# RWKV-7 scan of a hybrid encoder: preparation by channel, a stacked state product, and no GpSimd in the loop

## The chip, the cores and the metric

The kernel runs on one core of one Trainium2 chip, as one program. The metric is the device time of one execution in microseconds (us). The kernel before has a median of 3509.16 us over three runs (3502.91 to 3512.4). The profile is of one further execution, of 3521.26 us.

## The reference, cut to what matters

One encoder layer over two sequences (512 and 1024 tokens, each with the same 16 meta tokens ahead of it). Half of the width is an RWKV-7 group of 8 heads of 64, run forward and backward in time; the other half is attention. The scan, for each head and direction, is

```
kk = k * k_k per head, divided by its norm
k_dir = k * (1 + (a - 1) * k_a)
sa = S @ (-kk)
S  = S * w + outer(sa, kk * a) + outer(v, k_dir)     # w: decay by channel
o  = S @ r
bonus = sum(r * (k_dir[0] + k_dir[1]) * r_k) * v
```

Here `w` is a decay that comes from a small matrix product, a tanh and exponentials, and `a` a sigmoid of another one. Everything is float32.

## The kernel before, in words

The program is a row of stages, each with its own buffers: `project` (normalise and transpose the input), `columns` (the projection to r, k, v and the small inputs of decay and rate), `qkv`, `attend`, `scan`, `mixout`, `ffn`. The change touches `columns`, `scan` and their tables.

`columns` makes 13 blocks of 128 channels, each over all tokens: three groups of 24 products with 512 tokens on TensorE, a shift over neighbouring tokens on VectorE (`shift`), and, for the 12 blocks of r, k and v, a transpose to token-major order on TensorE (`turn`) and a copy on VectorE (`turned`), stored to memory as `rkv`.

`scan` works by chunks of 64 tokens, as a linear-algebra form of the recurrence. A unit is 128 tokens (two chunks) of one direction. Unit 0 is the meta tokens of both sequences; units 1 to 24 are 12 tiles in each direction, taking turns, so two successive units belong to different directions. Each unit passes three parts:

- prep: products with the small inputs (`logits`), tanh, a running sum of the decay over the chunk (`cum`, with the sum of a whole chunk in `sum`), exponentials on ScalarE (`decay`), products that weigh r, k and kk with them (`tilde` on VectorE; `kkr`, `unit`, `weigh`, `pair` on GpSimd), transposes of four arrays to channel-major order (`turnK`, `turnB`: eight and eight), the products within a chunk (`gram0`, `gram1`), masks, the start of the inverse (`first`, on GpSimd), and `dv`.
- level: the inverse of a triangular matrix by five doublings, each with a product `y`, a mask, a product `t`, an add and a transpose; `x0` is the transpose on VectorE with which level 1 begins.
- back: for both chunks in turn `carry` (the state's share), `u`, `solve`, `U`, `state` (what the chunk adds to the state), `H` (the add on VectorE, the decay of the state on GpSimd), and then `emit` and `out`.

What sets the order is a table of due times: `scan_order` gives every step of unit u the time u plus an offset (prep from u - 1.4 on, level from u, back from u + 1.6) and sorts them. Each engine goes through this one list, and issues in its order what is its own. So an engine does, in one period, prep of unit u, levels 1 and 2 of unit u - 1, levels 3 to 5 of unit u - 2, and back of unit u - 3. An engine that waits in its list holds up everything behind it. Engines wait for each other by counting semaphores; all prep products share three banks of PSUM in turn (`claim`, `taken`, `evicted`).

The lines that matter in the profile: `y` is L1556, `t` L1565, `turnK`/`turnB` L1523, `gram` L1532, `carry` L1600, `solve` L1571, `state` L1578 and L1583, `emit` L1619, `dv` L1544, `logits` L1508, `cum` L1512, `sum` L1515; on VectorE `tilde` is L1421, L1422 and L1424, `x0` L1443, a level's mask L1449 and add L1456; on GpSimd `weigh` is L1286 and L1288, `pair` L1291 and L1293. A float32 product is two instructions in the trace.

## Time and profile before

| | before |
|---|---|
| median of three runs | 3509.16 us (3502.91 to 3512.4) |
| the profiled execution | 3521.26 us, span 3519.5 us |
| TensorE busy in the span | 2968.1 us (84%) |
| VectorE busy | 1513.7 us (43%) |
| ScalarE busy | 747.2 us (21%) |
| GpSimd busy | 1002.3 us (28%) |
| `columns` | 128 to 392 us of the span |
| `scan` | 1060 to 2051 us of the span |

Read it so: the shares are means over stages with different limits, so they say little of the scan alone. For the scan one reads, stretch by stretch, what TensorE did, what it waited for, and at which of its two clocks it ran (PEclk 1.0 is 2.4 GHz, 0.5 is 1.2 GHz).

### The profile page before, as it was taken

What the parts mean: (1) busy time and instruction counts of PE and PEld (TensorE: products, weight loads), DVE (VectorE), ACT (ScalarE), POOL (GpSimd) and SP (SyncE); (2) the same over time, 40 slices, a digit from 0 to 9 for tenths busy, and PEclk for the clock granted to TensorE, in tenths of its full rate; (3) what the DMA queues carried; (4) which work ended last, traced back from release to release, by engine and by line L of the source; (5) the groups of instructions that cost most, each with busy time, mean ns of one, the idle gap of its engine ahead of it and who ended that gap; (6) DMA issues with size and microseconds to landing.
All of it is one profiled execution on the core that took longest, in us unless ns stands there. A gap on an engine that the chain in (4) does not pass through costs nothing. (4 is left out here: it accounts for less than half of the span.)

```text
span 3519.5 us, 63187 instructions
## 1 busy us (share of the span) xinstructions
PE 2968.1 (84%) x26231; PEld 2531.6 (72%) x26231; DVE 1513.7 (43%) x2442; ACT 747.2 (21%) x1266; POOL 1002.3 (28%) x637
## 2 busy tenths in 40 slices
PE   2799797999995887878878838969999967999996
PEld 1588684555554776767777826669999966999995
DVE  5234463344443455555554426632333253222324
ACT  2111111233332122222222111121212212211221
POOL 3111040000005335453443225532322322322322
PEclk9999895589985588887876759979999987999998
DMA  4122211000002011111110033342222105222210
GB/s 144 58 61 60 87 46 45 13 13 12 12 7 68 24 34 42 39 43 38 42 39 26 17 128 112 121 150 60 60 72 60 48 24 156 60 66 65 62 46 36
DMA packets 183963, 201.87 MB, mean 57 GB/s; under 512 B 13879, under 2 KB 141111, under 8 KB 183771
## 3 DMA queue, kind: packets, MB, share of 16 engines
q1 hardware_dynamic: 183770, 199.06, 18.3%
q8 instruction: 152, 2.49, 0.3%
q14 instruction: 41, 0.33, 0.0%
HBM read 155.06 MB, written 43.96 MB: 57 GB/s over the span
## 5 line engine op out<-in xcount | busy, mean ns | idle before, releaser
L2088 POOL TENSOR_TENSOR ff_w_lo<-ff_w,ff_w_hi 128x1024 fp32r<-128x1024 f32 x132 | 313.6, 2398 | 755.3 <-ACT ff_w_hi L2115 565.5
L2248 PE MATMUL ff_gu<-ff_x_hi,ff_w_hi 128*128 128x384 f32 x1408 | 472.2, 335 | 2.8 <-DVE ff_x_lo L2168 2.8
L2248 PE MATMUL ff_gu<-ff_x_hi,ff_w_lo 128*128 128x384 f32 x1408 | 471.7, 335 | 0.0
L2248 PE MATMUL ff_gu<-ff_x_lo,ff_w_hi 128*128 128x384 f32 x1408 | 471.6, 335 | 0.0
L1556 PE MATMUL sc_lb<-sc_X,sc_G 64*64 64x32 f32 x4000 | 182.8, 247 | 140.2 <-DVE sc_X L1443 138.8
L2179 DVE SCALAR_TENSOR_TENSOR ff_th<-ff_th,ff_gu 128x384 f32<-128x384 f32 x88 | 48.8, 554 | 581.1 <-ACT ff_th L2128 581.1
L1556 PEld LDWEIGHTS sc_lb<-sc_X,sc_G 64*64 64x64 f32 x4000 | 168.0, 167 | 149.4 <-DVE sc_X L1443 141.5
L2248 PEld LDWEIGHTS ff_gu<-ff_x_hi,ff_w_hi 128*128 128x128 f32 x1408 | 265.3, 188 | 4.4 <-DVE ff_x_lo L2168 3.6
L2248 PEld LDWEIGHTS ff_gu<-ff_x_hi,ff_w_lo 128*128 128x128 f32 x1408 | 265.3, 188 | 0.8
L2248 PEld LDWEIGHTS ff_gu<-ff_x_lo,ff_w_hi 128*128 128x128 f32 x1408 | 265.2, 188 | 0.0
L2193 DVE TENSOR_TENSOR ff_y<-ff_dn,ff_y 128x512 f32<-128x512 f32 x264 | 180.4, 690 | 136.5 <-PE ff_dn L2261 136.2
L935 PE MATMUL at_S<-at_kT,at_qT 64*128 64x512 f32 x320 | 210.5, 778 | 0.8 <-DVE at_qT L843 0.8
L2261 PE MATMUL ff_dn<-ff_w_hi,ff_a_lo 128*128 128x512 f32 x528 | 205.8, 390 | 0.0
L2261 PE MATMUL ff_dn<-ff_w_lo,ff_a_hi 128*128 128x512 f32 x528 | 205.8, 390 | 0.0
L2261 PE MATMUL ff_dn<-ff_w_hi,ff_a_hi 128*128 128x512 f32 x528 | 205.4, 389 | 0.0
L1565 PE MATMUL sc_lb<-sc_XT,sc_Y 64*64 64x32 f32 x4000 | 178.5, 251 | 1.9 <-DVE sc_Y L1449 1.9
L1565 PEld LDWEIGHTS sc_lb<-sc_XT,sc_Y 64*64 64x64 f32 x4000 | 167.8, 172 | 16.6 <-issue 7.9
L960 PEld LDWEIGHTS at_O<-at_kv,at_probsT 128*64 128x64 f32 x2560 | 101.0, 162 | 101.4 <-issue 66.4
L1320 POOL TENSOR_TENSOR sc_H<-sc_H,sc_WC 128x512 f32<-128x512 f32 x44 | 45.9, 1044 | 398.5 <-DVE sc_H L1475 398.5
L2128 ACT ACTIVATE ff_th<-ff_gu 128x384 f32<-128x384 f32 x88 | 43.3, 492 | 504.9 <-PE ff_gu L2248 504.9
L862 DVE TENSOR_REDUCE at_top<-at_S 128x1 f32<-128x1024 f32 (+1 forms) x96 | 100.3, 1045 | 115.8 <-PE at_S L935 114.2
L1256 POOL MEMSET sc_rk<- 128x1024 f32 x1 | 1.0, 952 | 516.8 <-POOLq L104 516.8
(251 smaller groups left out, 5800.6 us busy)
## 6 DMA issues: line engine op xcount, KB each, us to landing
ff_w<-in_w_ffn_in SPq DMA_DIRECT2D x88, 512.0 KB, 5.0
ff_w<-in_w_ffn_out SPq DMA_DIRECT2D x44, 512.0 KB, 3.7
sc_rk<-scratch_rkv SPq DMA_DIRECT2D x24, 512.0 KB, 3.4
scratch_rkv<-co_tm SPq DMA_DIRECT2D x12, 768.0 KB, 3.9
pj_x<-in_x SPq DMA_DIRECT2D x13, 512.0 KB, 3.6
co_w<-in_w_in SPq DMA_DIRECT2D x13, 512.0 KB, 4.6
scratch_scan<-sc_out SPq DMA_DIRECT2D x24, 260.0 KB, 2.1
mo_sc<-scratch_scan SPq DMA_DIRECT2D x24, 260.0 KB, 2.9
```

Source lines behind the costliest of these rows:

```text
L862: v = step.inc(nc.vector.tensor_reduce(top[:, h % 2:h % 2 + 1], S[:, h % 2].rearrange("p b c -> p (b c)")[:, 0:n * P], AX.X, ALU.max))
L935: last = nc.tensor.matmul(S[:, h % 2, b, :], qT[rows(h), q, h % 4, :], kT[rows(h), c:c + 512], start=True, stop=True)
L960: last = nc.tensor.matmul(O[c * 64:c * 64 + 64, h * HEAD:(h + 1) * HEAD], probsT[:, h % 2, at:at + P // 2], kv[:, first + k, P + g * HEAD: ...
L1320: nc.gpsimd.tensor_tensor(H[:, s], H[:, s], w, ALU.mult).then_inc(h_ok[s], 1)
L1556: last = nc.tensor.matmul(narrow(lb[half(c), s, narrow_of(h)], l), G[half(c), un.ring, c, h, half(c)], blocks(X[half(c), s, half(h)], l, s ...
L1565: last = nc.tensor.matmul(narrow(lb[half(c), s, slice(256 + 32 * h, 288 + 32 * h)], l), Y[half(c), s, l - 1, half(h)], blocks(XT[half(c), ...
L2088: nc.gpsimd.tensor_tensor(w_lo[:, q, x, :], w[:, q, x, :], w_hi[:, q, x, :].bitcast(F32), ALU.subtract).then_inc(done, 1)
L2128: nc.scalar.activation(th[:, :], gu[:, g, 0, 0:GRP], ACT.Tanh, scale=0.5).then_inc(th_done, 1)
L2179: v = step.inc(nc.vector.scalar_tensor_tensor(out=th[:, :], in0=th[:, :], scalar=1.0, in1=gu[:, g, 0, 0:GRP], op0=ALU.add, op1=ALU.mult))
L2193: nc.vector.tensor_tensor(y[:, t, c], dn[:, n % 4, :], y[:, t, c], ALU.add).then_inc(y_added, 1)
L2248: last = nc.tensor.matmul(gu[:, g, m, 0:GRP], ww[:, q, m, k * P:(k + 1) * P], xx[:, k, g * GRP:(g + 1) * GRP], start=(j == 0), stop=(j == ...
L2261: last = nc.tensor.matmul(dn[:, n % 4, :], aa[:, q, t * P:(t + 1) * P], ww[:, q, 2, c], start=(j == 0), stop=(j == len(parts) - 1))
```

## The change

In `columns`, r and k are no longer turned to token-major order. They are stored by channel (`chT`); k is turned once, multiplied with k_k and normalised there, for all tokens of a block at a time (`keys` on VectorE, `square` on ScalarE, `unit` on GpSimd), and turned back (`back`) to be stored by channel as kk. v is stored as before.

In `scan` the prep works on channel-major tiles. The running sum is made with the table as the moving operand, once including and once excluding the own token (four products of 256 columns in place of one of 512 and four of 2), so the shifted sum and the `sum` product go. The four weighing products `tB`, `tK`, `tC`, `tR` all run on VectorE and write the operands of `gram` directly; only two of them are then transposed (`turn0`, `turn1`). `first` is a predicated copy on VectorE onto an identity that ScalarE writes; the bonus is a product on TensorE; the decay of the state is on VectorE. `dv` is no longer a step of prep: its products follow `carry` into the same bank (`driven`). `state` takes both halves of a chunk's input stacked in 128 rows, in one product in place of two. `U1` is a scaled copy on ScalarE. GpSimd has nothing left in the loop.

TensorE's list, before, from the two `y` (levels 4 and 1) to the transposes of `turnB`:

```order
L1512 MATMUL sc_pb<-sc_tw,sc_tri 128x512
L1515 MATMUL sc_pb<-sc_halves,sc_tw 128x2 x4
L1578 MATMUL sc_st<-sc_UV,sc_Bt 64x64 x8
L1583 MATMUL sc_st<-sc_V,sc_Ct 64x64 x8
L1556 MATMUL sc_lb<-sc_X,sc_G 64x32 x32
L1565 MATMUL sc_lb<-sc_XT,sc_Y 64x32 x16
L1523 MATMUL sc_pb<-sc_ident,sc_We 128x128 x4
L1523 MATMUL sc_pb<-sc_ident,sc_Wd 128x128 x4
L1600 MATMUL sc_co<-sc_H,sc_KRT 128x128 x4
L1565 MATMUL sc_lb<-sc_XT,sc_Y 64x32 x16
L1523 MATMUL sc_pb<-sc_ident,sc_Bt 128x128 x4
L1523 MATMUL sc_pb<-sc_ident,sc_Ct 128x128 x4
```

The same place after (`cum` is now L1579, `y` L1619, `t` L1628, bonus L1585, `carry` L1667, `driven` L1636, the transposes L1593):

```order
L1579 MATMUL sc_pb<-sc_tri,sc_tw 128x256 x4
L1628 MATMUL sc_lb<-sc_XT,sc_Y 64x32 x16
L1642 MATMUL sc_co<-sc_U,sc_XT 64x64 x8
L1649 MATMUL sc_st<-sc_UV,sc_BC 64x64 x8
L1619 MATMUL sc_lb<-sc_X,sc_G 64x32 x32
L1628 MATMUL sc_lb<-sc_XT,sc_Y 64x32 x16
L1585 MATMUL sc_pb<-sc_r_k,sc_rkd 128x8 x4
L1667 MATMUL sc_co<-sc_H,sc_KRT 128x128 x4
L1636 MATMUL sc_co<-sc_UV,sc_G 64x64 x8
L1593 MATMUL sc_pb<-sc_ident,sc_BCT 128x128 x4
L1628 MATMUL sc_lb<-sc_XT,sc_Y 64x32 x16
L1593 MATMUL sc_pb<-sc_ident,sc_BCT 128x128 x4
```

Before, two sets of transposes and `carry` stood next to each other, and two more sets after one `t`. Now `carry` stands between the bonus and `driven`, and the two sets that are left stand apart. `cum` has twice the columns.

VectorE's list at the same place, before (the state's add, a mask, the three products of `tilde`, `x0`, a mask, an add):

```order
L1475 TENSOR_TENSOR sc_H<-sc_st,sc_H 64x4x64 x2
L1449 TENSOR_TENSOR sc_Y<-sc_lb,sc_level_mask 128x16x16
L1421 TENSOR_TENSOR sc_We<-sc_kk,sc_We 128x512
L1422 TENSOR_TENSOR sc_Wd<-sc_rk,sc_Wd 128x512
L1424 SCALAR_TENSOR_TENSOR sc_Bt<-sc_ta,sc_kw 128x512
L1443 STREAM_TRANSPOSE sc_X<-sc_XT 128x512
L1449 TENSOR_TENSOR sc_Y<-sc_lb,sc_level_mask 128x128x2
L1456 TENSOR_TENSOR sc_XT<-sc_lb,sc_XT 128x16x16
```

And after (`x0` is L1497, `kd` L1456, the add L1510, `rkd` L1461, `tB` L1467, the state's add and decay L1530 and L1536, `tK` L1469, the mask L1503, `tC` L1472, `tR` L1474):

```order
L1497 STREAM_TRANSPOSE sc_X<-sc_XT 128x512
L1456 TENSOR_TENSOR sc_kd<-sc_gate,sc_x 128x512
L1510 TENSOR_TENSOR sc_XT<-sc_lb,sc_XT 128x32x8
L1513 STREAM_TRANSPOSE sc_X<-sc_XT 128x512
L1461 TENSOR_TENSOR sc_rkd<-sc_kd,sc_x 128x512
L1467 TENSOR_TENSOR sc_BCT<-sc_lift,sc_Wi 128x4x2x64
L1530 TENSOR_TENSOR sc_H<-sc_st,sc_H 64x4x64 x2
L1536 TENSOR_TENSOR sc_H<-sc_H,sc_WC 64x4x64 x2
L1469 TENSOR_TENSOR sc_KRT<-sc_x,sc_We 128x4x2x64
L1503 TENSOR_TENSOR sc_Y<-sc_lb,sc_level_mask 128x16x16
L1472 TENSOR_TENSOR sc_BCT<-sc_kd,sc_Wi 128x4x128
L1474 TENSOR_TENSOR sc_KRT<-sc_x,sc_Wd 128x4x128
```

`x0` moved ahead of the weighing products; the state's four operations and two of the products now stand ahead of the mask of level 4.

The diff, cut to the scan's due times, the products, the state and the new part of `columns`:

```diff
+                def unit(m):
+                    n = k_of(m)
+                    pool.wait_ge(ssq_done, n + 1)
+                    wait(pool, kk_done, n)
+                    nc.gpsimd.tensor_tensor(inv[:, :], ssq[:, :], neg_half[:, :], ALU.pow).then_inc(inv_done, 1)
+                    pool.wait_ge(inv_done, n + 1)
+                    pool.wait_ge(sq_done, n + 1)
+                    kk = tm[:, m % 2, :, :].rearrange("p t (h c) -> p (t h) c", c=HEAD)
+                    nc.gpsimd.tensor_tensor(kk, kk, inv[:, :].unsqueeze(2).broadcast_to([P, 2 * TILES, HEAD]), ALU.mult).then_inc(kk_done, 1)
...
+                def keys(m):
+                    n = k_of(m)
+                    wait(dve, back_done, 4 * (n - 1))
+                    by = k_k[:, n * P:(n + 1) * P].unsqueeze(1)
+                    for b in range(4):
+                        dve.wait_ge(turn_done, 4 * (m - K_BLOCKS[0]) + b + 1)
+                        tiles = min(4, TILES - 4 * b)
+                        nc.vector.tensor_tensor(tm[:, m % 2, 4 * b:4 * b + tiles, :], tp[:, b, 0:tiles * P].rearrange("p (t f) -> p t f", f=P),
+                                                by.broadcast_to([P, tiles, P]), ALU.mult).then_inc(kq_done, 1)
+                    dve.wait_ge(sq_done, n + 1)
+                    wait(dve, inv_done, n)
+                    v = step.inc(nc.vector.tensor_reduce(ssq[:, :], sq[:, :, :].rearrange("p t (h c) -> p (t h) c", c=HEAD), AX.X, ALU.add))
+                    dve.wait_ge(vec, v)
+                    nc.vector.tensor_scalar(ssq[:, :], ssq[:, :], 1e-24, None, ALU.max).then_inc(ssq_done, 1)
...
+                def back(m):
+                    n = k_of(m)
+                    pe.wait_ge(kk_done, n + 1)
+
...
+                    for b in range(4):
+                        for t in range(4 * b, min(4 * b + 4, TILES)):
+                            last = nc.tensor.transpose(tp[:, b, (t % 4) * P:(t % 4 + 1) * P], tm[:, m % 2, t, :], ident[:, :])
+                        last.then_inc(back_done, 1)
...
+                for i in range(MB):
+                    pe.wait_ge(lo_done, i + 1)
+                    pe.wait_ge(hi_done, i + 1)
+                    group(i, 0)
+                    group(i, 1)
+                    if i - 1 in K_BLOCKS or i - 1 in V_BLOCKS:
+                        turn(i - 1)
+                    group(i, 2)
+                    if i - 2 in K_BLOCKS:
+                        back(i - 2)
...
-PREP = (("kkr", 0.0), ("logits", 0.02), ("square", 0.04), ("tanh", 0.06), ("ssq", 0.1), ("unit", 0.12), ("kd", 0.18), ("cum", 0.2),
-        ("shift", 0.27), ("decay", 0.3), ("weigh", 0.36), ("tilde", 0.4), ("turnK", 0.47), ("outK", 0.5), ("pair", 0.52),
-        ("turnB", 0.56), ("outB", 0.59), ("bonus", 0.62), ("gram0", 0.66), ("mask0", 0.7), ("gram1", 0.74), ("mask1", 0.79),
-        ("first", 0.84), ("dv", 0.88), ("outdv", 0.93))
-LEVEL = (("x0", 0.0),) + tuple((f"{x}{l}", (l - 1 + at) / 5) for l in range(1, LEVELS) for x, at in (("y", 0.05), ("mask", 0.25), ("t", 0.5), ("add", 0.75)))
-BACK = (("carry0", 0.03), ("u0", 0.08), ("solve0", 0.15), ("U0", 0.2), ("state0", 0.27), ("H0", 0.34),
-        ("carry1", 0.48), ("u1", 0.53), ("solve1", 0.6), ("U1", 0.65), ("state1", 0.72), ("H1", 0.79), ("emit", 0.87), ("out", 0.95))
+PREP = (("logitw", 0.0), ("tanhw", 0.02), ("logita", 0.04), ("eye", 0.05), ("tanha", 0.07), ("cum", 0.1), ("gate", 0.12), ("lift", 0.14),
+        ("kd", 0.17), ("decay0", 0.2), ("decay1", 0.25), ("rkd", 0.27), ("tB", 0.31), ("tK", 0.36), ("tC", 0.41), ("tR", 0.46),
+        ("bonus", 0.48), ("outbn", 0.5), ("turn0", 0.51), ("outT0", 0.54), ("turn1", 0.56), ("outT1", 0.59),
+        ("gram0", 0.62), ("mask00", 0.66), ("mask01", 0.7), ("gram1", 0.73), ("mask10", 0.77), ("mask11", 0.81), ("first0", 0.85), ("first1", 0.89))
+LEVEL = (("x0", -0.17),) + tuple((f"{x}{l}", (l - 1 + at) / 5) for l in range(1, LEVELS) for x, at in (("y", 0.05), ("mask", 0.25), ("t", 0.5), ("add", 0.75)))
+BACK = (("carry0", 0.03), ("U1_0", 0.1), ("solve0", 0.16), ("U0", 0.21), ("state0", 0.28), ("H0", 0.34),
+        ("carry1", 0.48), ("U1_1", 0.55), ("solve1", 0.61), ("U1", 0.66), ("state1", 0.73), ("H1", 0.79), ("emit", 0.87), ("out", 0.95))
...
+                    if name in ("decay0", "decay1"):
+                        x = int(name[5])
+                        slot = f"c{x}"
+                        taken(act, un, slot)
+                        wait(act, tR_ok, u)
+                        wait(act, tC_ok, u)
+                        both = bank_of(un, slot).rearrange("p (j x t) -> p j x t", j=2, x=2)
+                        cols = slice(2 * x * P, 2 * (x + 1) * P)
+                        part = lambda t: t[:, cols].rearrange("p (j t) -> p j t", j=2)
+                        nc.scalar.activation(part(Wi), both[:, :, 0, :], ACT.Exp, scale=HALF_DECAY)
+                        nc.scalar.activation(part(We), both[:, :, 1, :], ACT.Exp, scale=-HALF_DECAY)
+                        nc.scalar.activation(part(Wd), both[:, :, 0, :], ACT.Exp, scale=-HALF_DECAY).then_inc(w_ok, 1)
...
+                    if name == "tB":
+                        dve.wait_ge(w_ok, 2 * u + 2)
+                        dve.wait_ge(lift_ok, u + 1)
+                        if u >= 2:
+                            taken(dve, units[u - 2], "g11")
+                        nc.vector.tensor_tensor(outer(BCT[:, x]), chunks(lift[:, :]), chunks(Wi[:, :]), ALU.mult).then_inc(tB_ok, 1)
+                    if name == "tK":
+                        nc.vector.tensor_tensor(outer(KRT[:, un.ring]), chunks(x_in[:, x, 2, :]), chunks(We[:, :]), ALU.mult).then_inc(tK_ok, 1)
+                    if name == "tC":
+                        dve.wait_ge(kd_ok, u + 1)
+                        nc.vector.tensor_tensor(inner(BCT[:, x]), chunks(kd[:, :]), chunks(Wi[:, :]), ALU.mult).then_inc(tC_ok, 1)
+                    if name == "tR":
...
+                        odd = slice(1 - s, CHUNK, 2)
+                        nc.vector.copy_predicated(heads(XT[half(c), un.ring, :])[:, :, odd],
+                                                  level_mask[half(c), 1 - s, 0:1, odd].bitcast(U32).broadcast_to([CHUNK, RH, CHUNK // 2]),
+                                                  G[half(c), un.ring, c, :, half(c)][:, :, odd]).then_inc(first_ok, 1)
...
+                        for e in range(2):
+                            h = H[half(e), s, :, half(e)]
+                            w = WC[half(e), un.ring, :].rearrange("p (j c) -> p j c", c=2)[:, :, un.order[k]:un.order[k] + 1].broadcast_to([CHUNK, 4, CHUNK])
+                            last = nc.vector.tensor_tensor(h, h, w, ALU.mult)
+                        last.then_inc(h_ok[s], 1)
...
+                        for n in range(2):
+                            b = claim(un, f"c{n}")
+                            for j in range(2):
+                                last = nc.tensor.matmul(b[:, j * 256:(j + 1) * 256], tw[:, (2 * n + j) * P:(2 * n + j + 1) * P], tri[:, s, :], start=True, stop=True)
+                            fill(un, f"c{n}", last)
...
+                def driven(un, c, fresh):
+
+                    o = half(1 - c)
                     for h in range(RH):
-                        last = nc.tensor.matmul(co[half(c), c, half(h)], XT[half(c), un.ring, half(h)], x[half(c), half(h)], start=True, stop=True)
+                        last = nc.tensor.matmul(co[half(c), c, half(h)], G[o, un.ring, c, h, half(c)], UV[o, un.ring, c, half(h)],
+                                                start=fresh and h == 0, stop=True, skip_group_check=True)
+                    return last
...
-                            nc.tensor.matmul(st[half(e), half(j)], Bt[half(c), un.ring, ch], UV[half(c), un.ring, c, ch],
-                                             start=(j == 0), stop=False, skip_group_check=True)
-                    for j in range(4):
-                        for e in range(2):
-                            ch = half(2 * j + e)
-                            last = nc.tensor.matmul(st[half(e), half(j)], Ct[half(c), un.ring, ch], V[half(c), un.ring, ch],
-                                                    start=False, stop=True, skip_group_check=True)
+                            last = nc.tensor.matmul(st[half(e), half(j)], BC[:, un.ring, c, ch], UV[:, un.ring, c, ch], start=True, stop=True)
...
                         for j in range(4):
-                            last = nc.tensor.matmul(co[:, c, j * P:(j + 1) * P], KRT[:, un.ring, j, c * P:(c + 1) * P], H[:, s, j, :],
-                                                    start=(j == 0), stop=False, skip_group_check=True)
-                        last.then_inc(carried, 1)
+                            nc.tensor.matmul(co[:, c, j * P:(j + 1) * P], KRT[:, un.ring, j, c * P:(c + 1) * P], H[:, s, j, :],
+                                             start=(j == 0), stop=False, skip_group_check=True)
+                        driven(un, c, False).then_inc(carried, 1)
```

## Rows read from the trace of the kernel before

**Rows 1.** The page's head: span and number of instructions.
```profile
span 3519.5 us, 63187 instructions
```

**Rows 2.** Busy time by stretch (from:to, length, then engines; PEclk is granted clock).
```profile
1230.00:1986.00 756.00, 623.02 (x11640) 566.30 (x11640) 421.29 (x703) 182.35 (x329) 338.45 (x246) 0.80 0.12 37
1185.70:1223.90 38.20, 38.20 (x470) 33.77 (x470) 14.29 (x26) 7.33 (x13) 9.11 (x8) 0.50 0.10 29
1450.40:1474.20 23.80, 20.69 (x456) 18.19 (x454) 14.02 (x27) 7.56 (x14) 11.44 (x9) 1.00 0.12 36
1829.30:1863.30 34.00, 29.12 (x396) 27.62 (x398) 14.47 (x22) 3.28 (x7) 11.08 (x9) 0.50 0.06 19
128.00:392.00 264.00, 263.46 (x1394) 223.54 (x1393) 97.50 (x83) 35.75 (x76) 26.42 (x11) 1.00 0.18 52
```

**Rows 3.** Waits in the scan: engine, line, releaser, us in total, times, longest.
```profile
PE sc_lb L1556 <- DVE sc_X L1443: 138.8, 24, 6.2
```

**Rows 4.** One line, x0: durations min/median/max, first and last start.
```profile
L1443 DVE STREAM_TRANSPOSE sc_X<-sc_XT x25: 698/698/702, 1104.5 to 1985.7; 128x512 f32<-128x512 f32 x25
```

**Rows 5.** Timeline (start us, us, engine, line): VectorE beside GpSimd in one unit.
```profile
1473.02 0.69 DVE L1421 TENSOR_TENSOR sc_We<-sc_kk,sc_We 128x512 f32<-128x512 f32 x1 [0.80 <-ACT sc_We L1354]
1473.07 1.77 POOL L1286 TENSOR_TENSOR sc_kw<-sc_kk,sc_Wi 128x512 f32<-128x512 f32 x1 [0.18 <-ACT sc_We L1354]
1473.63 1.75 DVE L1422 TENSOR_TENSOR sc_Wd<-sc_rk,sc_Wd 128x512 f32<-128x512 f32 x1
```

**Rows 6.** Timeline of TensorE at the low clock, one unit.
```profile
1834.18 1.92 PE L1556 MATMUL sc_lb<-sc_X,sc_G 64*64 64x32 f32 x32 [6.13 <-DVE sc_X L1443]
1837.73 1.11 PE L1523 MATMUL sc_pb<-sc_ident,sc_We 128*128 128x128 f32 x4
1839.49 1.92 PE L1600 MATMUL sc_co<-sc_H,sc_KRT 128*128 128x128 f32 x8
1856.25 3.62 PE L1565 MATMUL sc_lb<-sc_XT,sc_Y 64*64 64x32 f32 x64
1859.81 1.97 PE L1619 MATMUL sc_co<-sc_UV,sc_G 128*64 128x64 f32 x32
1861.71 1.65 PE L1544 MATMUL sc_pb<-sc_UV,sc_G 64*64 64x64 f32 x26
```

**Rows 7.** Timeline of TensorE at the high clock, the same unit, later.
```profile
1865.61 1.13 PE L1600 MATMUL sc_co<-sc_H,sc_KRT 128*128 128x128 f32 x8 [0.25 <-ACT sc_out L1380]
1866.67 1.12 PE L1565 MATMUL sc_lb<-sc_XT,sc_Y 64*64 64x32 f32 x32
1867.63 1.12 PE L1571 MATMUL sc_co<-sc_U,sc_XT 64*64 64x64 f32 x16
1868.68 1.12 PE L1512 MATMUL sc_pb<-sc_tw,sc_tri 128*128 128x512 f32 x2
1869.64 0.95 PE L1515 MATMUL sc_pb<-sc_halves,sc_tw 128*128 128x2 f32 x8
```

**Rows 8.** Groups of TensorE by line: busy us, mean ns of one, idle before.
```profile
L1578 PE MATMUL sc_st<-sc_UV,sc_Bt 64*64 64x64 f32 x736 | 38.3, 241 | 3.1 <-ACT sc_UV L1374 2.0 <-DVE sc_H L1483 1.1
L1583 PE MATMUL sc_st<-sc_V,sc_Ct 64*64 64x64 f32 x736 | 35.4, 234 | 0.0
L1544 PE MATMUL sc_pb<-sc_UV,sc_G 64*64 64x64 f32 x800 | 34.3, 247 | 1.6 <-DVE sc_G L1435 1.6
L1571 PE MATMUL sc_co<-sc_U,sc_XT 64*64 64x64 f32 x768 | 61.7, 238 | 2.3 <-DVE sc_U L1469 2.3
```

**Rows 9.** Groups of VectorE and ScalarE by line, in the scan.
```profile
L1449 DVE TENSOR_TENSOR sc_Y<-sc_lb,sc_level_mask 128x256 f32<-128x256 f32 x125 | 52.9, 424 | 155.6 <-PE sc_lb L1556 154.9
L1352 ACT ACTIVATE sc_Wi<-sc_pb,sc_count 128x512 f32<-128x512 f32 x25 | 17.2, 687 | 66.6 <-DVE sc_cx L1417 66.6
L1374 ACT ACTIVATE sc_UV<-sc_co 64x512 f32<-64x512 f32 x48 | 28.3, 591 | 70.2 <-PE sc_co L1571 70.0
L1332 ACT ACTIVATE sc_WC<-sc_pb,sc_count 128x8 f32<-128x8 f32 x25 | 6.6, 265 | 0.0
```

More of the change, by code:

```diff
@@ L463, in _ @@
             def _(pe):
[L464 to L474 removed]
+                pe.wait_ge(const_loaded, 48)
@@ new lines, in group @@
+                def group(m, g):
+                    wait(pe, raw_done, 5 * (m - 1) + (1, 2, 5)[g])
+                    parts = [(w, x, k) for k in range(KT) for w, x in ((w_hi, h_hi), (w_lo, h_hi), (w_hi, h_lo))]
+                    for j, (w, x, k) in enumerate(parts):
+                        last = nc.tensor.matmul(mm[:, g, :], w[:, m % 2, k, :], x[:, k, g * 512:(g + 1) * 512],
+                                                start=(j == 0), stop=(j == len(parts) - 1))
+                        if g == 2:
+                            last = nc.tensor.matmul(mm[:, 3, 0:N_META], w[:, m % 2, k, :], x[:, k, META_COL:META_COL + N_META],
@@ L507, in qkv @@
+                for i in range(MB):
+                    pe.wait_ge(lo_done, i + 1)
[5 more added lines that the diff above has]
+                    group(i, 2)
+                    if i - 2 in K_BLOCKS:
+                        back(i - 2)
 def qkv(nc, d, hT):
@@ L1509, in prep @@
+                    if name == "logita":
+                        b = claim(un, "a")
+                        for j in range(4):
+                            cols = slice(j * P, (j + 1) * P)
+                            last = nc.tensor.matmul(b[:, cols], up[64:97, s, cols], lo[64:97, x, :], start=True, stop=True)
+                        fill(un, "a", last)
                     if name == "cum":
                         evicted(pe, un, "w")
-                        b = claim(un, "cum")
-                        fill(un, "cum", nc.tensor.matmul(b, tri[:, s, :], tw[:, :], start=True, stop=True))
@@ new lines, in prep @@
+                    if name == "bonus":
+                        pe.wait_ge(rkd_ok, u + 1)
+                        b = claim(un, "bn")
+                        for j in range(4):
+                            last = nc.tensor.matmul(b[:, 0:RH], rkd[:, j * P:(j + 1) * P], r_k[:, j, :], start=(j == 0), stop=(j == 3))
+                        fill(un, "bn", last)
+                    if name in ("turn0", "turn1"):
+                        c = int(name[4])
+                        pe.wait_ge(tB_ok, u + 1)
+                        pe.wait_ge(tC_ok, u + 1)
+                        b = claim(un, f"T{c}")
+                        for j in range(4):
+                            last = nc.tensor.transpose(b[:, j * P:(j + 1) * P], BCT[:, x, j, c * P:(c + 1) * P], ident[:, :])
+                        fill(un, f"T{c}", last)
```

776 lines of the change are left out of this document (377 added, 399 removed).

## The prediction

> **What bounds the kernel now.** I read the stretches with their busy times first. In `columns` TensorE is busy for 263.46 of 264 us at the high clock [rows 2]: there only its own work counts. In the steady part of the scan it is busy for 623 of 756 us, at a mean granted clock of 0.80; VectorE is busy for 421, ScalarE for 182, GpSimd for 338 [rows 2]. So TensorE is the busiest engine, with gaps. The list of waits says where these are: 138.8 us of them, in 24 waits of up to 6.2 us, are one line, `y` of level 1 waiting for `x0` on VectorE [rows 3]. The first `x0` starts at 1104.5 us and the 25th at 1985.7 [rows 4]: a unit takes 36.7 us on average. The steady stretch holds 21 of these periods, 756 / 21 = 36.0 us each, with 29.7 us of work on TensorE and 6.3 idle.
>
> Why `x0` is late, the timeline shows: it stands behind the weighing products, and these are slow. L1421 takes 0.69 us, and L1422, of the same shape, 1.75 us while GpSimd runs a product of its own, which takes 1.77 [rows 5]. This is what the change takes away.
>
> The third reading is the clock. After the wait the engine's clock is low: the `y` that waited 6.13 us takes 1.92 us, where a level's product takes 1.12 at the high clock [rows 6, 7]; `carry` takes 1.92 and 1.13. So work at the low clock costs some 1.7 times as much. In most periods the clock came back after the two sets of transposes and `carry`, which stand together there; in the period of [rows 6] it stayed low for 34.0 us and came back only behind `emit` and `dv` [rows 2, 6]. What matters most here: work without a gap does not bring it back. In the stretch of 38.2 us from 1185.7 on TensorE was busy all the time, and the clock was 0.50 throughout [rows 2].
>
> **TensorE's work, part by part.** With a mean clock of 0.80, 40% of a period of 36.0 us, or 14.4 us, is at the low clock; of these 6.3 are the wait and 8.1 work, worth 8.1 / 1.7 = 4.8 at the high clock. With the other 21.6 a unit's work is 26.4 us at the high clock.
>
> The edits, with means over both clocks, all near the path since TensorE bounds:
> - `state` needs one product in place of two: L1578 and L1583 are busy for 73.7 us in all [rows 8], 46 chunks, 1.6 us each; half of it goes twice a unit, -1.6 us.
> - `driven` replaces `dv`. `dv` works on both halves of the array in turn and takes 34.3 us / 25 = 1.4; `driven` works on one quarter at a time, like `solve`, which takes 61.7 / 48 = 1.3 a chunk [rows 8]. So 2.6 - 1.4 = +1.2 us. It also joins the chain from the state to `U1`, where `dv` was prepared early.
> - Two of four sets of transposes go: a set takes about 0.9 us at the low clock from start to start and 1.11 alone [rows 6], half of that at the high one: -0.9 to -1.8 us.
> - `logits` was a pair on different rows of the array; now `logitw` and `logita` run at different times. `cum` moves 4 x 256 columns in place of 512. One product of 512 columns takes 1.12 us at the high clock [rows 7]; each of the two adds most of this, +0.9 us, together +1.8.
> - The bonus has as many instructions as `sum` had (0.95 us [rows 7]): nothing.
>
> The sum is between -0.3 and +0.9 us; I take +0.3: 26.7 us at the high clock, 45.4 at the low one. TensorE's work does not shrink.
>
> **The waits.** `x0` now stands ahead of the products and no longer holds up anything: -6.3 us. Next in line are three others. I take 0.69 us for each product (L1421 without GpSimd, [rows 5]), 0.42 for an operation of 256 columns (L1449, [rows 9]), also for the two predicated copies, which the trace doesn't show (0.3 to 1.3 us each would be the ends; 0.42 is the same count of elements), 0.59 for an eviction, and for a half of the exponentials 0.27 + (0.69 - 0.27) / 2 = 0.48 each [rows 9].
> - `t` of level 4 waits for its mask. From the end of `solve0`: `U0` 0.6, then the second half of the exponentials, which stands behind `U0` in ScalarE's list, 1.4, `tB` 0.7, the state's four operations 1.7, `tK` 0.7, the mask 0.4: 5.5 us. TensorE meanwhile has `state0` 0.6, two `y` 2.2 and 0.8 of the wait below: 2.0 us idle at the high clock, 0.2 at the low one. Behind it are queued the bonus, `carry1` and both transposes.
> - `state0` waits for `U0`: 0.8 us.
> - `y` of level 3 waits for the last add and transpose on VectorE, behind the state's four operations, a mask, an add and the two copies: 4.9 us from `state1`, after a start late by some 0.7, against 4.1 on TensorE: 1.5 us at the high clock, nothing at the low one.
>
> That is 4.3 us of waits at the high clock, 1.0 at the low one. VectorE itself sums to about what it was: it loses 2.1 us of slowed products and four small operations and gains five products, four state operations and two copies. At 421 / 21 = 20 us of a period it does not bound. ScalarE goes from 9 to some 11 us: no bound.
>
> `columns`: r loses 4 x 14 transposes, k gains as many; the power of 28 columns on GpSimd and its product lie under a block of 20 us. Where the product meets `shift`, VectorE is slowed as in [rows 5], and `turn` may come 1 to 3 us late in four blocks: 0 to +12 us, I take 0, since `turn` has a group of products as cover. The meta inputs come in smaller pieces: at most some us at the start, taken as 0.
>
> **Which clock.** This decides. After the change the sets that stood around `carry` are apart: `carry1`, `driven` on a quarter of the array, a set, `t`, a set. `dv` no longer stands by `emit`. Only `cum`, now twice as long, is a long run of products on the whole array, and behind it come `t`, `solve0`, a wait, `state0`, two `y`, a wait, `t` and the bonus, of the kind in which the clock fell before. I expect the clock to rise at `cum`, to fall again within some 7 us, and to be low for the rest, as in the stretches of 38.2 and 34.0 us [rows 2].
>
> The period then is 45.4 + 1.0 = 46.4 us; 7 us at the high clock give back 2.0 net, since the wait of `t` grows by 1.8 when the work before it is faster; and I count a return at `emit` in every third period, 3.0 each, 1.0 on average: 43.4 us. 21 periods x (43.4 - 36.0) = +155 us. In the first three periods the clock was low before too; they lose the wait (3 x 5.3) and gain some 5: -11. The last 65 us of the scan are chains at the low clock in both: 0. The profiled execution took 3521 us, 1.8 more than its span of 3519.5 [rows 1], and nothing outside the span changes: 3521 + 155 - 11 = 3665 us. That execution lies 12 us above the median, so 3653; I say **3655 us**.
>
> **The rivals.**
> - The clock stays high. The period is 26.7 + 4.3 = 31.0 us, 21 x (31.0 - 36.0) - 11 = -116 us: 3395 us. The Trainium skill (TensorE: Matmul & The Clock Gate, "HAM oscillation — how this bites in real kernels") ties a lowered clock to idle gaps of the engine, and no gap over 2.0 us is left; by that rule this case comes out. For it also: the high stretches of before contain all kinds of products. Against it: the stretch of 38.2 us without a gap at 0.50 [rows 2], with which the rule doesn't agree. Chance 0.1.
> - The clock falls at the waits and comes back as before, 8.1 us of work at the low clock: 31.0 + 3.4 = 34.4, less than 36.0 by the exchange of a wait of 6.3 us for three of 4.3: 21 x -1.6 - 11 = -45 us, 3465 to 3490 us. For it: `carry1` and two sets are still within one stretch. Against it: `driven` and `t` between them. Chance 0.2; half of what lies near no change is in here.
> - The clock comes back in every period at `emit` or `gram`, besides `cum`: 39 to 41 us, +52 to +94 us, 3560 to 3605 us. Chance 0.17.
> - The slow case, the forecast, decides from the point where over half of a unit's work is at the low clock: 36.0 us are reached at 31.0 + 5.0, which is 12.1 us of low clock. Chance 0.5, its own range 3600 to 3730 us.
> - GpSimd's work doesn't slow the products, so that only the order counts: `x0` is ahead of them anyway, so this changes little. Chance 0.03, around 3500.
>
> **How the numbers follow.** Of this kernel, 0.3% (10 us) is what a measurement can tell from no change. Slower: 0.5 + 0.17 + 0.01 = 0.68. Faster: 0.1 and most of 0.2, 0.27. Within: 0.05. The range from 3455 to 3735 leaves out the case of the high clock (0.1), the lower end of the second (0.04) and the upper end of a clock that is low all the time (46.4 us a period, 3716 us, with late transposes in `columns` on top; 0.05).
>
> **What would show it.** Right: VectorE's products at 0.69 us, no wait for `x0`, waits of `t` for the mask of level 4 and of `state0` for `U0`, and a granted clock of 0.55 to 0.65 over the steady scan, with high stretches beginning at `cum`. The step on the clock is wrong if the mean is 0.8 or more; the step on the work, if TensorE's busy time at one clock differs by over 1 us a unit from 26.7; the one on the waits, if TensorE waits over 5 us a unit. If the mean clock is low and the time still falls, then the low-clock price of 1.7 is wrong.

## The result and the profile after

The changed kernel takes 3752.6 us (median of 4 runs, 3740.5 to 3758.0), the kernel before 3506.0 beside it: 1.070 times as long (95% interval 1.066 to 1.073). Forecast were 3655 us with a range from 3455 to 3735. The direction and the low clock came out as forecast, the size did not.

The head of the page, and busy time by stretch (from:to, length, PE, PEld, DVE, ACT, POOL, granted clock, DMA share, GB/s):

```profile
span 3753.1 us, 61361 instructions
PEclk9999886688865555555555555998999996999998
```
```profile
128.00:392.00 264.00, 264.00 (x1380) 221.66 (x1379) 109.24 (x76) 48.29 (x97) 71.14 (x19) 1.00 0.23 69
1064.00:2283.00 1219.00, 1134.57 (x13138) 998.25 (x13138) 472.75 (x883) 266.47 (x598) 8.91 (x9) 0.56 0.11 29
1257.55:1264.35 6.80, 4.66 (x128) 4.34 (x128) 4.93 (x10) 1.54 (x5) 0.00 (x0) 1.00 0.01 2
1264.35:1305.34 40.99, 40.75 (x402) 35.44 (x402) 14.09 (x27) 8.75 (x17) 0.00 (x0) 0.50 0.12 34
1257.55:2165.50 907.95, 861.37 (x10038) 756.21 (x10038) 361.52 (x678) 202.49 (x453) 0.00 (x0) 0.57 0.10 29
```

`columns` is the same stretch of full work as before [rows 2]; it ends some 5 us later (last `co_mm` product at 394.2 us for 389.4), having begun 1.4 later. The loss is in the scan, in the fives of the PEclk line. Its clock repeats exactly: 6.80 us at 1.00, then 40.99 at 0.50, 19 times over in the last row: 907.95 / 19 = 47.79 us a unit, where the kernel before had 36.0. In the 40.99 us TensorE is busy for 40.75. VectorE is busy for 19 us of a unit and GpSimd for none. The line `x0`, which answers to [rows 4], runs from 1099.6 to 2202.7 us, and nothing waits for it any more:

```profile
L1497 DVE STREAM_TRANSPOSE sc_X<-sc_XT x25: 702/704/705, 1099.6 to 2202.7; 128x512 f32<-128x512 f32 x25
```

What TensorE waits for in those 19 units (us in total, times, longest), in place of [rows 3]:

```profile
PE sc_lb L1628 <- DVE sc_Y L1503: 33.6, 19, 1.9
PE sc_st L1649 <- ACT sc_UV L1418: 12.9, 19, 0.7
```

These are `t` of level 4 waiting for its mask, and `state0` for `U0`, as named beforehand. The timeline shows why the mask is late: VectorE does `tB`, the state's two additions and two scalings, `tK`, and only then the mask.

```profile
1309.07 0.69 DVE L1467 TENSOR_TENSOR sc_BCT<-sc_lift,sc_Wi 128x512 f32<-128x512 f32 x1 [0.79 <-ACT sc_Wd L1386]
1309.68 0.85 DVE L1530 TENSOR_TENSOR sc_H<-sc_st,sc_H 64x256 f32<-64x256 f32 x2
1310.56 0.86 DVE L1536 TENSOR_TENSOR sc_H<-sc_H,sc_WC 64x256 f32<-64x256 f32 x2
1311.45 0.69 DVE L1469 TENSOR_TENSOR sc_KRT<-sc_x,sc_We 128x512 f32<-128x512 f32 x1
1312.17 0.42 DVE L1503 TENSOR_TENSOR sc_Y<-sc_lb,sc_level_mask 128x256 f32<-128x256 f32 x1
```

TensorE over the same place and the low stretch before it, which answers to [rows 6, 7]:

```profile
1268.17 2.05 PE L1667 MATMUL sc_co<-sc_H,sc_KRT 128*128 128x128 f32 x8
1270.15 1.97 PE L1636 MATMUL sc_co<-sc_UV,sc_G 64*64 64x64 f32 x16
1272.05 1.11 PE L1593 MATMUL sc_pb<-sc_ident,sc_BCT 128*128 128x128 f32 x4
1273.09 1.92 PE L1628 MATMUL sc_lb<-sc_XT,sc_Y 64*64 64x32 f32 x32
1274.94 1.11 PE L1593 MATMUL sc_pb<-sc_ident,sc_BCT 128*128 128x128 f32 x4
...
1299.65 2.07 PE L1572 MATMUL sc_pb<-sc_lo,sc_up 33*128 33x128 f32 x8
1301.65 3.78 PE L1579 MATMUL sc_pb<-sc_tri,sc_tw 128*128 128x256 f32 x8
1305.37 1.12 PE L1628 MATMUL sc_lb<-sc_XT,sc_Y 64*64 64x32 f32 x32
1306.33 1.12 PE L1642 MATMUL sc_co<-sc_U,sc_XT 64*64 64x64 f32 x16
1308.13 0.69 PE L1649 MATMUL sc_st<-sc_UV,sc_BC 128*64 128x64 f32 x16 [0.68 <-ACT sc_UV L1418]
1308.74 2.06 PE L1619 MATMUL sc_lb<-sc_X,sc_G 64*64 64x32 f32 x64
1312.65 0.63 PE L1628 MATMUL sc_lb<-sc_XT,sc_Y 64*64 64x32 f32 x7 [1.85 <-DVE sc_Y L1503]
```

Read the starts. At the low clock `t` begins at 1273.09 and the next stage at 1274.94: 1.85 us. At the high clock `t` begins at 1305.37 and `solve` at 1306.33: 0.96. `cum` has the engine for 3.7 us, the clock rises at its end (1305.34), and it falls again at 1312.16, within the gap of 1.85 us that ends at 1312.65.

### The profile page after: what moved, and what is told of

It reads as the page before. It is cut to its first block and busy times, and to the rows that moved or that the text cites. A ratio compares the mean times of both kernels' runs of the same rounds, so it can differ in the third digit from the quotient of the medians.

```text
span 3753.1 us, 61361 instructions
## 1 busy us (share of the span) xinstructions
PE 3303.3 (88%) x25595; PEld 2809.1 (75%) x25595; DVE 1486.7 (40%) x2477; ACT 806.0 (21%) x1489; POOL 636.7 (17%) x350
## 5 line engine op out<-in xcount | busy, mean ns | idle before, releaser
L1628 PEld LDWEIGHTS sc_lb<-sc_XT,sc_Y 64*64 64x64 f32 x4000 | 205.3, 207 | 66.8 <-DVE sc_Y L1503 42.4
L1628 PE MATMUL sc_lb<-sc_XT,sc_Y 64*64 64x32 f32 x4000 | 218.2, 280 | 39.5 <-DVE sc_Y L1503 39.5
L1619 PEld LDWEIGHTS sc_lb<-sc_X,sc_G 64*64 64x64 f32 x4000 | 193.4, 190 | 44.7 <-issue 36.1
L1619 PE MATMUL sc_lb<-sc_X,sc_G 64*64 64x32 f32 x4000 | 206.3, 267 | 2.6 <-DVE sc_X L1513 2.5
L547 PE MATMUL co_mm<-h_hi,co_w_hi 128*128 128x512 f32 x312 | 133.6, 428 | 13.2 <-POOL co_w_lo L402 13.2
```

The lines of the kernel that those rows point to most:

```text
L547: last = nc.tensor.matmul(mm[:, g, :], w[:, m % 2, k, :], x[:, k, g * 512:(g + 1) * 512], start=(j == 0), stop=(j == len(parts) - 1))
L1619: last = nc.tensor.matmul(narrow(lb[half(c), s, 32 * h:32 * h + 32], l), G[half(c), un.ring, c, h, half(c)], blocks(X[half(c), s, half(h)] ...
L1628: last = nc.tensor.matmul(narrow(lb[half(c), s, 256 + 32 * h:288 + 32 * h], l), Y[half(c), s, l - 1, half(h)], blocks(XT[half(c), un.ring, ...
```

## The experiments

Times are medians; the changed kernel's is 3752.6, that of before 3505 to 3508 beside each group. "A period" is the mean from the fourth `x0` to the 24th: 36.4 us before, 47.8 after.

### e1_order: the same instructions in another order

```
-LEAD, LEVEL_SPAN, BACK_AT = 1.4, 1.5, 1.6
+LEAD, LEVEL_SPAN, BACK_AT = 1.7, 1.5, 1.5
```


> The changed kernel with two numbers of its order altered, LEAD 1.4 to 1.7 and BACK_AT 1.6 to 1.5: every instruction is the same, only their order on the engines differs. The theory that the loss is the clock (full-array products spread too thinly by the order): the steady clock rises from 0.57 to 0.9 or more, the period falls from 47.8 us to 28 to 33, and the time from 3752 to 3290 to 3410 us, below the kernel before. The rival, that the loss is the work itself (double cum, the driven products on the state's path, five products more on VectorE): the same work takes the same time, period 46 to 49 us, 3700 to 3790 us.

Measured: 3360.7 us, 0.959 times the kernel before (0.952 to 0.966). The period is 29.9 us, its shortest ones 26.5:

```profile
1188.30:1786.40 598.10, 596.54 (x10575) 533.52 (x10574) 367.57 (x715) 218.72 (x480) 0.00 (x0) 0.87 0.16 46
```

TensorE is busy for 596.5 of 598.1 us: it is the same work with no wait at all, at a mean clock of 0.87. So it is not the work that made the change slow. The clock stays below the 0.9 that was expected. One unit that lies wholly at the high clock gives TensorE's work there:

```profile
1463.92:1490.38 26.46, 26.42 (x537) 23.81 (x536) 18.49 (x38) 10.89 (x24) 0.00 (x0) 1.00 0.19 53
```

### e2_low: an order in which full-array products stand alone

```
-LEAD, LEVEL_SPAN, BACK_AT = 1.4, 1.5, 1.6
+LEAD, LEVEL_SPAN, BACK_AT = 1.5, 1.5, 1.45
```


> The changed kernel with LEAD 1.5 and BACK_AT 1.45: again only the order. Here cum and the transposes stand alone between products of quarters of the array. The clock theory: the clock stays at 0.50 for the whole steady scan, with hardly a wait, so the period is TensorE's work at the low clock. That measures the term of the prediction: 45.4 us if the price of 1.7 held, 49 to 51 us by start-to-start times in the trace of the changed kernel (a level's product 1.85 us low and 0.955 high, a factor of 1.94): 3775 to 3850 us. The rival, that work or VectorE sets the period: 47.8 us as before, 3752 us.

Measured: 3720.7 us. Missed: no unit of the steady scan is wholly at the low clock. Four units of 38 us with a high stretch of 20.5 us are among the others, and the mean is 47.1; most of the rest take 48.5 and 50.4 us in turn, and two such units share one high stretch of 6.8 us. One of these high stretches, and the low one that follows:

```profile
1235.17:1242.00 6.83, 3.97 (x98) 3.50 (x96) 5.02 (x10) 2.60 (x10) 0.00 (x0) 0.99 0.01 2
1242.00:1334.00 92.00, 87.36 (x963) 79.65 (x964) 32.94 (x62) 18.62 (x39) 0.00 (x0) 0.50 0.11 31
```
```profile
1277.74 1.22 PE L1567 MATMUL sc_pb<-sc_up,sc_lo 33*128 33x512 f32 x1
1277.74 1.22 PE L1572 MATMUL sc_pb<-sc_lo,sc_up 33*128 33x128 f32 x4
1278.75 1.06 PE L1567 MATMUL sc_pb<-sc_up,sc_lo 33*128 33x512 f32 x1
1278.76 1.06 PE L1572 MATMUL sc_pb<-sc_lo,sc_up 33*128 33x128 f32 x4
```

Here `logitw` and `logita` are neighbours and run at once: 2.1 us for both, where the changed kernel's trace has 2.0 for each.

What the low clock costs can be read from the changed kernel and checked here. There, of the 26.4 us that a unit's work takes at the high clock (e1), 4.66 are done in the high stretch, and the other 21.8 take 40.75 us at the low clock: 1.87 times as much. Here two units are 87.36 us of work at the low clock and 3.97 at the high one; at 1.87 that is (87.36 + 7.4) / 2 = 47.4 us a unit at the low clock, and 2.0 more without the overlap: 49.4 us, again 1.87 times 26.4. The prediction had 45.4.

### e3_fill: three useless products in the gap

```
+("fill", 0.435)   # between y of level 1 and t of level 4
...
+if name == "fill":
+    b = claim(un, "bn")
+    for j in range(3):
+        nc.tensor.matmul(b[:, j * P:(j + 1) * P], ident[:, :], ident[:, :], start=True, stop=True)
```


> The changed kernel with three products of 128x128 by 128 columns a unit added on TensorE in front of t of level 4, where the engine waits 1.7 us for the mask anyway; their results are not used. More work and no instruction less. The clock theory: they keep or bring back the high clock behind cum, through carry1 and the transposes; period 39 to 40 us, 24 x -8.5 = -205, 3500 to 3600 us. The rival, that work counts: 3 x 0.27 to 0.49 us are hidden in the wait or add up to 0.5 us a unit: 3750 to 3770 us.

Measured: 3621.0 us, 132 less than without them; the period is 41.5 us and the mean clock of the scan 0.70 for 0.57. The gain is less than the 205 expected: in about half of the units the clock is high for 34 us (for 24 in two of them), in the others for 6.8 or not at all. The added products only fill a part of a wait whose end the mask sets (0.83 us of it is left in front of `t` below), so they save no time themselves: the gain comes with the clock. One of the long high stretches goes on across another wait, of 1.67 us, that of `y` of level 3:

```profile
1256.70:1290.50 33.80, 29.70 (x571) 26.35 (x568) 20.34 (x39) 11.80 (x27) 0.00 (x0) 1.00 0.15 42
```
```profile
1262.95 1.12 PE L1632 MATMUL sc_lb<-sc_XT,sc_Y 64*64 64x32 f32 x32 [0.83 <-DVE sc_Y L1503]
1280.97 1.12 PE L1623 MATMUL sc_lb<-sc_X,sc_G 64*64 64x32 f32 x32 [1.67 <-DVE sc_X L1513]
```

So a wait of nearly the length of the gap in the changed kernel doesn't always lower the clock.

### e4_x0early: the kernel before, with x0 alone moved

```
-LEVEL = (("x0", 0.0),) + ...
+LEVEL = (("x0", -0.17),) + ...
```


> The kernel before, with one number altered: x0 goes from 0.0 to -0.17 among the level's due times, so that it stands ahead of the weighing products on VectorE; TensorE's order is the same. If the wait for x0 is what lowers the clock in the kernel before, both go: period from 36.0 us to 27 to 30, 24 x -6 to -9 = -145 to -215, 3290 to 3365 us. If the clock falls anyway in the stretches of level products, only the wait of 5.8 us a unit goes, less what comes late behind it: 30 to 32 us, 3365 to 3420 us. The rival, that the products slowed by GpSimd hold up something else next (tilde, the mask of level 4): 34 to 36 us, 3460 to 3510 us.

Measured: 3341.7 us, 0.953 (0.947 to 0.960). This is the changed kernel's move of `x0` with nothing else, and GpSimd working as before (322 us of these 588):

```profile
1186.50:1774.60 588.10, 549.21 (x11113) 489.37 (x11112) 401.17 (x677) 176.47 (x320) 321.95 (x240) 0.92 0.16 48
```

The period falls by 7 us to 29.4, more than the wait of 5.8 us, since the clock rises from 0.80 to 0.92 with it. Two units that lie wholly at the high clock give the work of the kernel before there, 25.6 and 26.1 us:

```profile
1421.15:1449.53 28.38, 26.13 (x567) 23.24 (x566) 20.00 (x36) 8.73 (x16) 16.15 (x12) 1.00 0.17 50
1449.53:1477.81 28.28, 25.58 (x559) 22.65 (x558) 20.13 (x36) 8.75 (x17) 16.17 (x12) 1.00 0.17 51
```

### e5_turns and e9_together: which products must stand together

e5 sets `turn1` to 0.515, right behind `turn0`. e9 moves both sets ahead of `carry1`:

```
-("bonus", 0.48), ("outbn", 0.5), ("turn0", 0.51), ("outT0", 0.54), ("turn1", 0.56), ("outT1", 0.59)
+("bonus", 0.472), ("turn0", 0.474), ("turn1", 0.476), ("outbn", 0.5), ("outT0", 0.54), ("outT1", 0.59)
```


> The changed kernel with turn1 at 0.515 in place of 0.56, so that the two sets of transposes stand together right behind carry1 and its driven products; all else is the same. In the kernel before, the clock came back where carry1 and two sets stood within one stretch. The clock theory, with this split as the part of the change that lost the return: a high stretch in most periods behind the transposes besides the one at cum, period 41 us instead of 47.8, 24 x -6.8 = -160: 3560 to 3640 us. If driven, on quarters of the array, is enough to keep the clock low: 47 to 48 us, 3735 to 3760 us. By TensorE's work alone the order changes nothing: 3752 us.

> The changed kernel with both sets of transposes ahead of carry1, right behind the bonus, so that 16 operations on the full array (two sets and carry1) stand together and driven comes after them. In e5_turns the sets stood together too, but behind driven, and the clock did not come back (3732 us). If driven, on quarters of the array between carry1 and the transposes, is what keeps the clock from returning there: a second high stretch in each period begins behind carry1, period 41 to 43 us, 3580 to 3640 us. If the place in the period decides and not what stands together: 47 to 48 us, 3730 to 3755 us.

Measured: e5 3731.9 us, a period of 47.5; e9 3592.0 us, 40.8. In e5's low stretch the two sets take 1.9 us right behind `driven`, and the clock stays low. In e9, TensorE around the return:

```profile
1342.13 1.87 PE L1585 MATMUL sc_pb<-sc_r_k,sc_rkd 128*128 128x8 f32 x8
1343.86 1.95 PE L1593 MATMUL sc_pb<-sc_ident,sc_BCT 128*128 128x128 f32 x8
1345.60 1.82 PE L1667 MATMUL sc_co<-sc_H,sc_KRT 128*128 128x128 f32 x8
1347.35 0.97 PE L1636 MATMUL sc_co<-sc_UV,sc_G 64*64 64x64 f32 x13
```
```profile
1319.90:1347.20 27.30, 26.52 (x256) 24.33 (x256) 10.26 (x20) 6.07 (x17) 0.00 (x0) 0.50 0.15 42
1347.20:1360.90 13.70, 12.04 (x276) 10.47 (x275) 8.89 (x17) 4.44 (x7) 0.00 (x0) 1.00 0.05 13
```

Two sets and `carry1` run for 3.5 us, behind the bonus, which has all of the array too, the clock rises at the end of `carry1`, and stays high for 13.7 us, until the engine waits 1.67 us for `y` of level 3. So the first case holds, in time and place: with `driven` behind `carry1` and the sets, and no longer between them, the clock comes back there. One thing I had not expected: `cum`, at 1327.75 within the low stretch and 3.7 us long, no longer raises the clock in these units. There is still one high stretch in most units, a longer one. In a few units of the same trace `cum` does raise the clock, with the same groups ahead of it (it starts at 1530.14 in one, and the clock is high from 1534.9 on). So which products stand together doesn't settle it alone; the moment at which they run may count as well, and no run here moves a group in time and leaves its neighbours as they are.

### e6_pool: two products back on GpSimd, where TensorE is fast

In the order of e1, `tC` and `rkd` are issued by GpSimd with the same waits.

> The changed kernel in the order of e1_order (3361 us, TensorE without waits), with two of its products, tC and rkd, put back on GpSimd. It tests the change's own claim where TensorE is fast. If the products of VectorE that run beside GpSimd's cost what the trace of the kernel before shows (1.75 us for 0.69) and VectorE's list is near the path: tB, tK and tR come 2 to 4 us later in each unit, period 31 to 34 us for 29.9, 3390 to 3450 us. If VectorE's slack (290 of 470 us busy) hides it: 3350 to 3375 us.

Measured: 3364.2 us, 0.961 (0.958 to 0.964); e1 had 0.959. No cost that can be seen, though a small one could hide: the steady clock was 0.90 for e1's 0.87, and the fourth `x0` came 14 us later. The trace says why this is no measure of the contention: GpSimd's product has met hardly any product of VectorE.

```profile
1404.83 1.27 POOL L1358 TENSOR_TENSOR sc_BCT<-sc_kd,sc_Wi 128x512 f32<-128x512 f32 x1 [2.29 <-ACT sc_Wd L1402]
```
```profile
1405.86 0.79 DVE L1478 TENSOR_TENSOR sc_BCT<-sc_lift,sc_Wi 128x512 f32<-128x512 f32 x1
```

`tB` begins 0.24 us before `tC` ends, and takes 0.79 for 0.68. So in this order two products of the loop can be on GpSimd at no cost that shows; what several in a row cost VectorE stays as [rows 5] show it.

### e7_tuned: due times chosen for the clock

All three lists of due times are set anew (LEAD 1.45, BACK_AT 1.75; `H0` from 0.34 to 0.4, `carry1` 0.48 to 0.42, `y1` from 0.01 to -0.08, `x0` from -0.17 to -0.29, and other shifts); instructions are the same.

> The changed kernel with the due times of all three lists, LEAD and BACK_AT set anew, chosen so that products of the full array stand in every stretch; instructions are the same. The clock theory: the clock is high nearly all the steady scan, the period is TensorE's work at the high clock, 26 to 28 us by the shortest periods of e1_order (26.5): 3361 - 24 x 2 to 3.5 = 3275 to 3320 us, the fastest so far. If waits or the clock take it back: 29 to 31 us, 3340 to 3400 us.

Measured: 3272.3 us, 0.933 (0.931 to 0.934), the fastest of all. From 1189.7 us on the clock isn't lowered until 1735.8, behind the last `x0`, and TensorE hardly stops:

```profile
1189.70:1735.80 546.10, 542.59 (x11330) 502.93 (x11329) 395.04 (x760) 221.77 (x497) 0.00 (x0) 1.00 0.18 51
```

The period is 25.8 us. In this order `logitw` and `logita` overlap too.

### e8_logits: the pair as neighbours again

```
-("logitw", 0.0), ("tanhw", 0.02), ("logita", 0.04)
+("logitw", 0.0), ("logita", 0.001), ("tanhw", 0.02)
```


> The changed kernel with logita right behind logitw on TensorE, as the pair stood in the kernel before; nothing else is moved. In the trace of e2_low, where they happen to be neighbours, the two run on different rows of the array at once and take 2.1 us together at the low clock, apart 2.0 each. So the term of the split, taken as 0.9 us in the prediction, is 2 us at the low clock: period 45.8 us, 24 x -2.0, 3695 to 3715 us, if the clock keeps its pattern. If they don't overlap or only shift the wait: 3750 us. If the shift against cum brings the clock back more often: under 3650 us.

Measured: 3679.8 us, 73 less, of two runs that lie 28 us apart; the profiled one is 59 less. Expected were 24 x 2.0 = 48. The period is 45.6 us, 2.2 less, with the mean clock of the scan at 0.57 as before, so most of this is work, by the overlap seen in e2. What is beyond 48 us stays open; the high stretches lie less regularly in this trace.

### e10_nowait: the gap taken away

```
-("H0", 0.34)
+("H0", 0.38)
```


> The changed kernel with H0 behind the mask of level 4 on VectorE, so that t of level 4 no longer waits (1.7 to 1.85 us a unit, the only gap of the steady period over 1 us; the gap of 0.7 us before state0 stays). It is the counterpart of e3_fill, where the same gap was filled with full-array products (3621 us). If the idle gap is what lowers the clock, as the Trainium skill's rule on idle gaps has it (TensorE: Matmul & The Clock Gate, section on HAM oscillation): the high stretch goes on past t of level 4 through carry1 and lasts longer than 6.8 us in every period, 38 to 42 us a period, 3520 to 3620 us. If what lowers it is the run of products on quarters of the array before the gap: the high stretch stays 6.8 us long, the period loses at most the gap, 46 to 47.8 us, 3710 to 3755 us.

Measured: 3540.6 us, 212 less, for a gap of at most 1.85 us in each of 24 units (39.5 us in all). The period is 39.0. In about half of the units the high stretch now lasts 23.9 us, past `t` of level 4, the bonus, `carry1` and the transposes:

```profile
1292.63:1316.52 23.89, 21.54 (x467) 19.06 (x467) 17.27 (x33) 7.78 (x18) 0.00 (x0) 1.00 0.17 44
```

In others it does end after 6.8 us without the gap, as here, where `y`, `t` of level 4 and the bonus follow one another without a wait and `carry1` is at the low clock again:

```profile
1415.24 2.06 PE L1619 MATMUL sc_lb<-sc_X,sc_G 64*64 64x32 f32 x64
1417.25 1.12 PE L1628 MATMUL sc_lb<-sc_XT,sc_Y 64*64 64x32 f32 x32
1418.30 1.35 PE L1585 MATMUL sc_pb<-sc_r_k,sc_rkd 128*128 128x8 f32 x8
1419.50 2.05 PE L1667 MATMUL sc_co<-sc_H,sc_KRT 128*128 128x128 f32 x8
```

So the gap tips the balance, but the clock can fall without it, and in e3 it stays high across one of 1.67 us. That the products on quarters of the array ahead of the gap bring the engine to where a gap can lower its clock is my reading; no run takes them away and leaves the gap.

### e11_hpool: one product back on GpSimd

VectorE only adds to the state, GpSimd scales it in one operation as before; due times are those of the change.

```
-nc.vector.tensor_tensor(h, h, w, ALU.mult)            # two of them
...
+nc.gpsimd.tensor_tensor(H[:, s], H[:, s], w, ALU.mult).then_inc(h_ok[s], 1)
```


> The changed kernel with one of the four products put back: the state is scaled by GpSimd, in one operation as in the kernel before (1.04 us), and VectorE only adds. All due times are those of the change. The mask of level 4, which stands behind the state's operations on VectorE, comes 0.9 us sooner, so the gap before t of level 4 shrinks from 1.7 to 1.85 us to some 0.9. If that gap tips the clock, as e3_fill and e10_nowait say: the high stretch goes on in some or most periods, 38 to 44 us a period, 3530 to 3670 us; GpSimd's extra latency of some 0.5 us is hidden until carry1. If half of the gap is enough to lower the clock, the period stays 47 to 48 us: 3735 to 3755 us.

Measured: 3613.4 us, 139 less. The gap before `t` of level 4 is at most 1.1 us, the period 42.4, the mean clock of the scan 0.64. So undoing a part of "nothing on GpSimd" makes the changed kernel faster, not because GpSimd is quick (its one operation takes 1.04 us, VectorE's two 0.86) but because VectorE's list ahead of the mask is 0.9 us shorter.

### e12_x0late: x0 put back

`x0` goes back from -0.17 to 0.0 among the level's due times.

> The changed kernel with x0 put back to 0.0 among the level's due times, behind the mask of level 4 on VectorE, so that y of level 1 waits for it again; nothing else is moved. In the kernel before, taking that wait away was worth 7 us a unit (e4_x0early). If the clock is what counts, the wait falls into the stretch where the clock is lost anyway: 0.65 to 1.7 us a unit more and the same 6.8 us of high clock, 47.8 to 49.5 us a period, 3752 to 3795 us. If x0's place is worth here what it is worth there: 3900 us or more.

Measured: 3793.0 us, 40 more; the period is 49.5 us, with waits for `x0` of up to 3.6. The move that gave 164 us in the kernel before is worth 40 in this one.

## Why the prediction missed

Right were:
- the wait for `x0` goes, and the two waits that come: `t` of level 4 1.70 to 1.85 us (forecast 2.0), `state0` 0.68 (0.8). The third, `y` of level 3, isn't there at the low clock, as said.
- TensorE's work at the high clock. I had 26.7 us a unit; e1's shortest periods, without a wait, are 26.5, with 26.4 of work. It had been added up as 26.4 for the kernel before, where e4 shows 25.6 to 26.1, and +0.3 for the edits. The terms of these in fact come to -0.4 to +0.5, not to -0.3 to +0.9; the value taken lies in both.
- the clock's pattern: it rises at `cum`, stays high for 6.8 us (7) and is low for the rest, and its mean is 0.57 (0.55 to 0.65). Work without a gap did not bring it back in the 41 us that follow. The 7 us were partly luck: they were argued from the kind of the products, but in the steady units every high stretch ends in the gap, and with the gap gone about half of them last longer (e10).
- `columns` cost some 3 us, within 0 to 12, and VectorE and ScalarE, at 19 and 11 us of a unit, are far from full.

Wrong was the step "work at the low clock costs some 1.7 times as much", and with it "26.7 us at the high clock, 45.4 at the low one". I took the factor from the durations of whole groups, 1.92 for 1.12 us and 1.92 for 1.13 [rows 6, 7]. Such a duration runs until the last product has come out, and the next group starts before that: the level's product that starts at 1273.09 takes 1.92 us, and the group behind it starts after 1.85. From start to start a level's product takes 1.85 and 0.96 us, 1.9 times as much, and a unit of the changed kernel 49.4 us (by the changed kernel's trace and e2) for 26.4, 1.87 times. The kernel before had the same factor in its own trace: two of a level's products take 1859.81 - 1856.25 = 3.56 us from start to start [rows 6], 1.78 each, and one at the high clock 1867.63 - 1866.67 = 0.96 [rows 7], a factor of 1.85.

The period by the prediction's own terms: 43.4 + 4.0 for the price (49.4 - 45.4) - 0.8, since at that price the 4.66 us of work in the high stretch give back more (4.66 x 0.17), + 1.0 for the return at `emit`, which I counted in every third unit and which never came = 47.6; measured 47.8. Over the 21 units from the fourth `x0` (1206.8 us) to the last, 47.4 us each, that makes +240 us, where I had +155. The start gained 23 us for 11, and from the last `x0` on the program lost 17 for 0. The mis-sized price alone is 21 x 3.2 = 67 us of the 98 by which 3655 fell short, and the return that never came 21; with the price right the forecast would have been 3722, inside its range, and with both 3743, outside it.

Three smaller sizes were off as well. The predicated copies, taken at 0.42 us each, take 0.72. The split of `logits` was taken as 0.9 us at the high clock, 1.5 at the prediction's price of the low one; there it is 2.0 by e2. And I priced the gap at `t` of level 4 as itself, 2.0 us. It was worth 212 / 24 = 8.8 us a unit (e10), because the high stretch ended there. The forecast of a low clock came out, but its reason, that the kind of products alone lowers it, was half of it. The rule of the Trainium skill (TensorE: Matmul & The Clock Gate, "HAM oscillation — how this bites in real kernels"), that idle gaps lower the clock, agrees in direction with e10, e3 and e11, where less of a gap gave more of the high clock. It does not account for 40.99 us at 0.50 in which TensorE was busy for 40.75, nor for the units of e10 where the clock fell with no wait of over 0.7 us ahead of it, and here the measurement decides.

The change as a whole: the move of `x0` pays (164 us in e4); the work costs hardly more than before at the high clock (26.4 us a unit in e1, 25.6 to 26.1 in e4 for the kernel before); what cost 247 us is the order, in which products on quarters of the array part those on all of it, and VectorE's operations on the state delay a mask. The return behind `carry1` comes back when `driven` no longer stands between `carry1` and the transposes (e9; taking away only `t` between the sets does not bring it back, e5). Not settled is when a lone `cum` raises the clock: it does in every unit of the changed kernel and in a few units of e9, and not in the others of e9. So what exactly lowers and raises the clock stays open; that the loss is the clock, and that the order decides it, is shown.
